# A hybrid block: the opening of the delta layers reordered, with merged gate units

### What does this kernel compute?

```python
def hybrid_mixer(h, w_in, conv_w, a_log, dt_bias, dn_out_norm, sb_q_norm, sb_k_norm,
                 w_branch_a, w_branch_b, w_out):
    b, t, _ = h.shape
    dn_qkv, dn_z, dn_b, dn_a, sb_q, sb_k, sb_v, gate_a, gate_b = split_cols(h @ w_in)
    qkv = jax.nn.silu(causal_depthwise_conv(dn_qkv, conv_w))
    q, k, v = jnp.split(qkv, 3, axis=-1)
    q = l2norm(to_heads(q, DN_HEADS, DN_HEAD_DIM))
    k = l2norm(to_heads(k, DN_HEADS, DN_HEAD_DIM))
    v = to_heads(v, DN_HEADS, DN_HEAD_DIM)
    beta = jax.nn.sigmoid(dn_b.astype(jnp.float32)).transpose(0, 2, 1)
    g = (-jnp.exp(a_log.astype(jnp.float32))
         * jax.nn.softplus(dn_a.astype(jnp.float32) + dt_bias.astype(jnp.float32))).transpose(0, 2, 1)
    o_a = gated_delta_rule_chunked(q, k, v, g, beta).transpose(0, 2, 1, 3)
    o_a = rmsnorm(o_a, dn_out_norm) * jax.nn.silu(dn_z.reshape(b, t, DN_HEADS, DN_HEAD_DIM).astype(jnp.float32))
    y_a = o_a.reshape(b, t, DN_WIDTH).astype(h.dtype) @ w_branch_a
...
    o_b = stick_breaking_attention(qb, kb, vb).transpose(0, 2, 1, 3).reshape(b, t, SB_WIDTH)
    y_b = o_b @ w_branch_b
    merged = jax.nn.sigmoid(gate_a) * y_a + jax.nn.sigmoid(gate_b) * y_b
    return merged @ w_out
...
for l in range(DEPTH):
    x = x + FFN_HALF * swiglu(rmsnorm(x, ffn1_norm[l]), ffn1_w_in[l], ffn1_w_out[l])
    x = x + hybrid_mixer(rmsnorm(x, mix_norm[l]), ...)
    x = x + FFN_HALF * swiglu(rmsnorm(x, ffn2_norm[l]), ffn2_w_in[l], ffn2_w_out[l])
```

### Which lines change?

- The gates b and a become one unit `ba` of 128 columns: two loads of 32 columns each, b at column 0 and a at column 32; each gate is read from its own partitions of the same bank. `FIRST` is reordered.
- The root of the norm is turned into a row by two transposes of the broadcast column (`root`), where ScalarE scaled the identity twice and TensorE multiplied it by ones.
- The first query's unit is copied out of its bank by ScalarE, and VectorE runs its convolution from the copy.
- The 20 transposes of the identity go; `DELTA_PLAN` gets a step of weight 2 ahead of the delta stage, and some units trade places. The unit `("ga", 3)` is cut into two halves of 128 columns.
- The convolution of the second query runs ahead of the decays, that of the first key behind the gates' sums.
- The SiLU of the next pair moves from the end of a pair to step 9 of its inversion.

```diff
@@ -207,13 +207,16 @@
 
 
 
-FIRST = [("sv", 0), ("sv", 1), ("q", 0), ("z", 0), ("b", 0), ("k", 0), ("a", 0), ("v", 0), ("q", 1)]
-B_AT, A_AT = FIRST.index(("b", 0)), FIRST.index(("a", 0))
-DELTA_BG = [pair_units(1)[1:] + [("sv", 2), ("sv", 3), ("gb", 0)], pair_units(2) + [("sq", 0), ("sk", 0)],
-            pair_units(3) + [("sq", 1), ("sk", 1), ("ga", 0)],
+FIRST = [("sv", 0), ("sv", 1), ("z", 0), ("q", 0), ("ba", 0), ("k", 0), ("v", 0), ("q", 1)]
+BA_AT = FIRST.index(("ba", 0))
+COPIED = FIRST.index(("q", 0))
+A_ROW = 32
+HALVED = (("ga", 3), ("gb", 3))
+DELTA_BG = [pair_units(1)[1:] + [("q", 2), ("sv", 2), ("sv", 3)], pair_units(2)[1:] + [("q", 3), ("sq", 0), ("sk", 0)],
+            pair_units(3)[1:] + [("gb", 0), ("sq", 1), ("sk", 1), ("ga", 0)],
             [("sq", 2), ("sk", 2), ("ga", 1), ("ga", 2), ("gb", 1), ("gb", 2)]]
 
-SB_BG = [[("ga", 3), ("gb", 3), ("gb", 3.5), ("sq", 3), ("sk", 3)], [("wa", c) for c in range(4)]]
+SB_BG = [[("ga", 3), ("ga", 3.5), ("gb", 3), ("gb", 3.5), ("sq", 3), ("sk", 3)], [("wa", c) for c in range(4)]]
 LAST = [("wb", c) for c in range(4)] + [("wo", c) for c in range(4)]
...
@@ -222,9 +225,11 @@
 WARM = 20
 PIECES = 4
 
+HEAD_WEIGHT = [2]
 FRONT_WEIGHT = [2, 2]
-DELTA_WEIGHT = [2] + [1] * 12 + [1.3, 1, 1, 1.5, 2]
+DELTA_WEIGHT = [3.5] + [1] * 12 + [1.3, 1, 1, 1.5, 2]
 SB_WEIGHT = [4, 3, 0]
+SILU_AT = 9
 
 
 def plan(units, weights):
@@ -235,8 +240,10 @@
 
 
 numbers = lambda units: [MIX1_ORDER.index(u) for u in units]
-DELTA_PLAN = sum((plan(numbers(units), (DELTA_WEIGHT if at else FRONT_WEIGHT + DELTA_WEIGHT)) for at, units in enumerate(DELTA_BG)), [])
-SB_PLAN = plan(numbers(SB_BG[0]), [3, 2, 0]) + plan(numbers(SB_BG[1]), 3 * SB_WEIGHT)
+DELTA_PLAN = sum((plan(numbers(units), (DELTA_WEIGHT if at else HEAD_WEIGHT + FRONT_WEIGHT + DELTA_WEIGHT)) for at, units in enumerate(DELTA_BG)), [])
+DELTA_EVAC = [DELTA_PLAN[0] + DELTA_PLAN[1]] + DELTA_PLAN[2:]
+DELTA_SPLIT = [[], DELTA_EVAC[0] + DELTA_EVAC[1]] + DELTA_EVAC[2:]
+SB_PLAN = plan(numbers(SB_BG[0]), [2, 1, 0]) + plan(numbers(SB_BG[1]), 3 * SB_WEIGHT)
 
 MEM_WEIGHT = {"s0": 1, "s1": 2.9, "t0": 0, f"t{M2_BATCHES - 1}": 3, f"v{M2_BATCHES - 1}": 0}
...
 
     kind, c = MIX1_ORDER[r]
-    n = 128 if kind in "ba" or (kind, int(c)) == ("gb", 3) else 256
-    start = {"q": 0, "k": D, "v": 2 * D, "z": 3 * D, "b": B_COL, "a": A_COL, "sq": SB_COL, "sk": SB_COL + D,
+    n = 128 if kind == "ba" or (kind, int(c)) in HALVED else 256
...
@@ -439,6 +447,16 @@
                     for j in range(3):
                         done = heads_loaded[k % 2] if h + j else raw_loaded[slot]
                         sp.dma_start(dst[:, :, j, h, :], src[:, :, h, j, :]).then_inc(done, 16)
+
+            def load_gates(b, k, l):
+
+                slot = k % RING
+
+                sp.wait_ge(lo_ready, RING * b + (k + 1))
+                sp.sem_inc(loads_begun, 1)
+                dst = raw[:, slot, 0:KB * P].rearrange("p (k n) -> p k n", k=KB)
+                for c0, at, done in ((B_COL, 0, raw_loaded[slot]), (A_COL, A_ROW, gates_loaded)):
+                    sp.dma_start(dst[:, :, at:at + A_ROW], cols("w_in", l, c0, A_ROW)).then_inc(done, 16)
 
             def load_pieces(b, k, l):
...
@@ -675,8 +696,9 @@
 
             def turn_row(e, bank):
 
-                pe.wait_ge(diag_ready, e + 1)
-                ins = mm(ps[:, bank, 0:S], cc("ones"), diag, start=True, stop=True)
+                pe.wait_ge(root_ready, e + 1)
+                for t in range(ST):
+                    ins = nc.tensor.transpose(ps[:, bank, t * P:(t + 1) * P], rstd[:, t:t + 1].to_broadcast([P, P]), ident)
                 ins.then_inc(row_turned, 1)
...
@@ -862,6 +884,7 @@
                         ins = mm(ps[:, 6 + i, S:2 * S], cc("ones"), sq[:, 0, i * S:(i + 1) * S], start=True, stop=True)
                     ins.then_inc(dl_pe, 1)
 
+                yield
                 pe.wait_ge(rows_dve, ROWS_DVE.at(l, "cols"))
                 front(0)
                 yield
@@ -1021,7 +1044,6 @@
                         at = (n * ST + t) * HEADS
                         ins = mm(ps[:, 7, at:at + HEADS], row[:, t * P:(t + 1) * P], ident[0:HEADS, 0:HEADS], start=True, stop=True)
                 ins.then_inc(rows_pe, 1)
-                warm(2)
                 with_units(delta(l), DELTA_PLAN, lambda r: unit1_parts(l, b, r))
                 with_units(chain(*(stick(l, c) for c in range(NPAIR))), SB_PLAN, lambda r: unit1_parts(l, b, r))
                 pe.wait_ge(sb_dve, SB_DVE.at(NPAIR * l + NPAIR - 1, "o"))
...
@@ -1339,6 +1361,8 @@
                 fn(hi[:, slot, 0:width], raw[:, slot, 0:width], ACT.Copy).then_inc(hi_ready, 1)
 
             def mix_split(b, r):
+                if r == BA_AT:
+                    act.wait_ge(gates_loaded, 16 * (b // LAYER1_TURNS) + 16)
                 split(b, r, mix1_width(r))
 
...
@@ -1368,12 +1392,9 @@
                     ins = fn(junk[:, t, :], x[:, t, :], ACT.Square, accum_out=ss[:, t:t + 1])
                 own.link(ins)
 
-            def diagonal():
-
-                own.link(rsqrt(rstd[:, 0:ST], ss[:, 0:ST], 1.0 / D))
-                for t in range(ST):
-                    ins = fn(diag[:, t * P:(t + 1) * P], ident, ACT.Copy, scale=rstd[:, t:t + 1])
-                ins.then_inc(diag_ready, 1)
+            def root():
+
+                rsqrt(rstd[:, 0:ST], ss[:, 0:ST], 1.0 / D).then_inc(root_ready, 1)
 
             def take_row(e, bank):
...
@@ -1426,6 +1447,8 @@
                             ins = fn(dst[:, t, :], v[:, t, :], ACT.Copy, scale=rstd[:, t:t + 1])
                         ins.then_inc(bank_free[bank], 1)
                         return
+                elif r == COPIED:
+                    dst = entry_q
                 elif kind in arena:
                     dst = arena[kind][:, int(2 * c):int(2 * c) + n // P, :]
                 else:
...
@@ -1447,7 +1470,6 @@
                 for buf in (kT, qT, vT, zT):
                     ins = fn(buf[:, sl, :], buf[:, sl, :], ACT.Silu)
                 ins.then_inc(fr_act, 1)
-                act.preload_act_table_set(LOGS)
 
             def pre_squares(l, c):
 
...
@@ -1497,13 +1519,17 @@
                     wv = lambda name: act.wait_ge(dl_dve, DELTA_DVE.at(g, name))
                     if c:
                         output_roots(c - 1)
-                    for _ in range(1 + 2 * (LEVELS - 1)):
+                    for at in range(1 + 2 * (LEVELS - 1)):
+                        if at == SILU_AT and c + 1 < NPAIR:
+                            silu_pair(l, c + 1)
                         yield
                     wv(f"y{LEVELS - 2}")
                     for h, rows in enumerate(ROWS):
                         ins = fn(whole[rows, :].rearrange("p (k n) -> p k n", n=P)[:, :, h * H:(h + 1) * H],
                                  y_half[rows, :].rearrange("p (k n) -> p k n", n=H), ACT.Copy)
                     ins.then_inc(dl_act, 1)
+                    if c + 1 < NPAIR:
+                        act.preload_act_table_set(LOGS)
                     yield
                     yield
                     wp("uw")
@@ -1511,9 +1537,7 @@
                     fn(w_k[:], ps[:, 5, :], ACT.Copy).then_inc(dl_act, 1)
                     wv("qdec")
                     fn(ps[:, 6:8, S:2 * S], qT[:, sl, :], ACT.Square, scale=QUERY_EPS).then_inc(dl_act, 1)
-                    if c + 1 < NPAIR:
-                        silu_pair(l, c + 1)
-                    else:
+                    if c + 1 == NPAIR:
                         pre_squares(l, 0)
                     yield
...
@@ -1613,20 +1637,20 @@
                         mix_split(b, 3)
                 evac1(l, 1)
                 mix_split(b, 4)
+                evac1(l, 2)
                 mix_split(b, 5)
-                evac1(l, 3)
+                evac1(l, COPIED)
                 mix_split(b, 6)
-                act.wait_ge(unit_done, RING * b + (B_AT + RING + 1))
-                fn(beta_r[:, :], ps[0:HEADS, B_AT % 2, 0:S], ACT.Exp, scale=-1.0).then_inc(bank_free[B_AT % 2], 1)
+                act.wait_ge(unit_done, RING * b + (BA_AT + RING + 1))
+                fn(beta_r[:, :], ps[0:HEADS, BA_AT % 2, 0:S], ACT.Exp, scale=-1.0).then_inc(rows_act, 1)
                 mix_split(b, 7)
-                mix_split(b, 8)
                 act.wait_ge(rows_dve, ROWS_DVE.at(l, "y"))
                 y, e = sq[0:HEADS, 0, 0:S], sq[0:HEADS, 0, S:2 * S]
                 own.link(fn(e, y, ACT.Abs))
                 own.link(fn(e, e, ACT.Exp, scale=-1.0))
-                fn(hcol[:, 2:3], hcol[:, 1:2], ACT.Exp)
+                fn(hcol[0:HEADS, 2:3], hcol[0:HEADS, 1:2], ACT.Exp)
                 fn(e, e, ACT.Ln, bias=1.0).then_inc(rows_act, 1)
-                mix_split(b, 9)
+                mix_split(b, len(FIRST))
                 act.wait_ge(rows_dve, ROWS_DVE.at(l, "g"))
                 fn(eg_r[:, :], g_r[:, :], ACT.Exp)
                 d = sq[0:HEADS, 1, S:2 * S]
@@ -1637,8 +1661,9 @@
                 ins.then_inc(rows_act, 1)
```

(60 more changed lines are left out.)

### What did one profiled run look like?

One profiled execution on the slowest core, in us unless ns is written; L12 is line 12 of the kernel. 1 busy time (PEld: TensorE's weight loads), 2 busy tenths in 40 slices (PEclk: granted clock), 3 DMA queues, 4 the chain that ended last, 5 costly groups with the idle time before them and its releaser, 6 DMA issues.

```text
span 2306.4 us, 41556 instructions
## 1 busy us (share of the span) xinstructions
PE 2255.9 (98%) x16573; PEld 2056.1 (89%) x16573; DVE 1067.5 (46%) x1871; ACT 1088.5 (47%) x1317; POOL 1694.4 (73%) x1340
## 2 busy tenths in 40 slices
PE   8999999999999999999999999999999999999998
PEld 7888999999988888898999998889898888898887
DVE  3334656323333333455553233334535765534766
ACT  5335444465433533464444734336654335565333
POOL 6998655556799899875564678996467997655996
PEclk9999999999999999999999999999999999999999
DMA  7554533334565555553343355565334556333663
GB/s 247 188 197 147 165 110 111 119 102 146 166 200 183 182 185 198 183 164 96 108 128 111 129 165 183 182 214 142 110 126 133 198 182 186 117 111 114 198 196 122
DMA packets 316525, 359.97 MB, mean 156 GB/s; under 512 B 20772, under 2 KB 295264, under 8 KB 316256
## 3 DMA queue, kind: packets, MB, share of 16 engines
q1 hardware_dynamic: 316026, 357.65, 48.2%
q10 hardware_dynamic: 358, 0.33, 0.0%
HBM read 356.91 MB, written 1.05 MB: 155 GB/s over the span
## 4 chain that ended last, share of the span: by engine, by line
PE 90%; DVE 5%; ACT 3%; POOL 1%; issue 1%; DMA 0%; SPq 0%; ACTq 0%; DVEq 0%
PE ps L778 23%; PE ps L589 21%; PE ps L621 17%; PE ps L626 9%; PE ps L655 4%; PE ps L908 1%; PE ps L890 1%; PE ps L1180 1%; PE ps L671 1%; POOL sb_lo L562 1%; PE ps L911 1%; PE ps L642 1%; PE ps L1232 1%; PE ps L817 1%; DVE sb_hT L1925 1%
## 5 line engine op out<-in xcount | busy, mean ns | idle before, releaser
L562 POOL TENSOR_TENSOR sb_lo<-sb_raw,sb_hi 128x512 fp32r<-128x512 f32 (+1 forms) x1336 | 1694.2, 1301 | 594.2 <-ACT sb_hi L1339 592.5
L1339 ACT ACTIVATE sb_hi<-sb_raw 128x2048 fp32r<-128x2048 f32 (+2 forms) x341 | 639.1, 1876 | 740.0 <-PE ps L626 358.6
L621 PE MATMUL ps<-sb_hT,sb_hi 128*128 128x512 f32 x1792 | 426.0, 390 | 0.0
L621 PEld LDWEIGHTS ps<-sb_hT,sb_hi 128*128 128x128 f32 x1792 | 332.7, 188 | 66.6
L778 PE MATMUL ps<-sb_hT,sb_hi 128*128 128x256 f32 x2304 | 309.0, 287 | 4.5 <-DVE sb_hT L2189 2.8
L778 PEld LDWEIGHTS ps<-sb_hT,sb_hi 128*128 128x128 f32 x2304 | 284.9, 191 | 10.6 <-DVE sb_hT L2189 3.2
L626 PEld LDWEIGHTS ps<-sb_hT,sb_lo 128*128 128x128 f32 x1792 | 229.8, 191 | 8.7
L1937 DVE TENSOR_TENSOR sb_yinv<-ps,sb_row 128x512 f32<-128x512 f32 x112 | 77.5, 692 | 337.2 <-PE ps L626 336.4
L626 PE MATMUL ps<-sb_hT,sb_lo 128*128 128x256 f32 x1792 | 232.4, 283 | 0.0
L589 PE MATMUL ps<-sb_hi,sb_o_h 128*128 128x512 f32 x560 | 219.8, 392 | 0.4 <-DVE sb_o_l L1944 0.4
L589 PE MATMUL ps<-sb_hi,sb_o_l 128*128 128x512 f32 x560 | 218.7, 390 | 0.0
(11 more groups left out here) (398 smaller groups left out, 3348.5 us busy)
## 6 DMA issues: line engine op xcount, KB each, us to landing
sb_raw<-in_ffn_w_in SPq DMA_DIRECT2D x88, 1024.0 KB, 5.1
sb_raw<-in_w_in SPq DMA_DIRECT2D x76, 1024.0 KB, 5.2
sb_raw<-in_ffn_w_out SPq DMA_DIRECT2D x44, 1024.0 KB, 5.0
sb_raw<-in_ffn_w_up SPq DMA_DIRECT2D x44, 1024.0 KB, 5.1
sb_raw<-in_ffn_w_down SPq DMA_DIRECT2D x22, 1024.0 KB, 4.9
sb_raw<-in_w_out SPq DMA_DIRECT2D x16, 1024.0 KB, 5.2
sb_raw<-in_w_branch_a SPq DMA_DIRECT2D x8, 1024.0 KB, 5.2
sb_raw<-in_w_branch_b SPq DMA_DIRECT2D x8, 1024.0 KB, 5.3
```

What stands on the lines that cost most here:

```text
L562: ins = nc.gpsimd.tensor_tensor(lo[:, slot, c], raw[:, slot, c], hi[:, slot, c].bitcast(F32), ALU.subtract)
L621: mm(ps[:, bank + i, :].rearrange("p (h n) -> p h n", h=2), wh[:, c, i * P:(i + 1) * P], hT_both[:, :, c, :], start=c == 0, stop=False, sk ...
L1339: fn(hi[:, slot, 0:width], raw[:, slot, 0:width], ACT.Copy).then_inc(hi_ready, 1)
```

### How fast was the old version?

| | us |
|---|---|
| median of 3 runs | 2310.06 (2309.27 to 2310.75) |
| the profiled execution, its time / span | 2308.6 / 2306.4 |
| TensorE matmul busy | 2255.9 (98%) |
| TensorE weight load busy (overlaps it) | 2056.1 (89%) |
| GpSimd busy | 1694.4 (73%) |
| ScalarE busy | 1088.5 (47%) |
| VectorE busy | 1067.5 (46%) |
| chain that ended last | PE 90%, DVE 5%, ACT 3%, POOL 1%, issue 1% |

### What was expected?

TensorE was taken to set the time. Work removed 10.8 us, turned root 1.6 and waits 3 summed to 15.4 us, so 2310 becomes 2295 us, range 2289 to 2303.

### What happened to the run time?

The kernel needs nearly the same time, 0.43% more.

The changed kernel took 2317.93 us (median of 5 runs, 2316.55 to 2318.67) against 2309.27 us before (5 runs, 2306.66 to 2310.75): ratio 1.0043, 95% interval 1.0033 to 1.0054. It is slower by 8.7 us, although TensorE has 88 matmuls less (16485 against 16573) and its busy sum fell from 2255.9 to 2251.8 us. The profiled execution took 2318.56 us, its span 2316.3 us.

A forecast was written before the change was run, and what follows sets the result against it.

The forecast's parts named there:

- the removal of TensorE work: Per mixer layer, 24 gate-unit matmuls (3.06 us) and 20 empty transposes (2.33 us) go: 5.4 us, 10.8 in two layers.
- hidden behind background units: Behind the delta stage's opening: SiLU, copies and convolutions moved on ScalarE and VectorE cost nothing, as TensorE is always busy.
- the 0.82 us wait before the gates' units: Opening of the delta stage: TensorE's 0.82 us wait for a convolution should go, since the query leaves its bank by copy.
- all waits together: Waits before the gate units and first inversion matmuls, less one added step without background: net 1.5 us per layer, 3 in all.
- one more step without background: First pair's 24 parts spread over more steps, leaving about one more step without background, a cost of 0.53 us.
- The turned row: Root of the norm: two transposes, 0.23 us, replace a 0.43 us ones product; 0.2 us in eight counted places, 1.6 us.
- The 1.56 us wait before the inversion: Before the first inversion matmuls: some 1.2 of 1.56 us should go, as the second query's convolution leaves the decay chain.
- its adverse case: Key's convolution behind the gate chain frees its bank late, narrow loads late: 8 to 9 us per layer, about 2313; slower 0.04.

The follow-up runs named there:

- both edits: The changed kernel with the first query's copy in a free PSUM bank instead of SBUF and the HEAD_WEIGHT 2.5 instead of 2: 2296.79 us, 0.9957 of before.

### Why was the prediction wrong?

The forecast was 2295 us, 15 us less than before, with the removal of TensorE work as its main term; measured were 2317.93 us, 8.7 us more than the 2309.27 us beside it.

**The main cause.** The first query is copied from PSUM to SBUF, and its convolution then reads both of its tensors from SBUF while GpSimd subtracts low parts all the time. One multiply-add took 1.4 to 1.5 us there instead of 0.48 us, the convolution 9.2 us instead of 3.6. The gates, the decays and the key's convolution queue behind it on VectorE, and TensorE waits for their banks, 1.89 and 5.48 us in the first mixer, and then runs 32 matmuls in 6.20 us instead of 4.09. With the copy put into PSUM and nothing else changed the kernel took 2302.0 us, 5.9 us under the kernel before beside it, where the changed kernel stood 8.7 us over: 14.6 us for the place of one copy. With the copy in SBUF and GpSimd's subtractions left out for these few us it took 2298.8 us, 9.3 us under.

The Trainium skill has this on the page "SBUF — State Buffer", section "Who interferes with whom": a VectorE instruction with two SBUF inputs contends with a GpSimd instruction that reads SBUF, one with at most one SBUF input (outside the two-port modes) does not. The traces agree: 0.48 us from PSUM under a busy GpSimd, 0.49 us from SBUF under an idle one, 1.41 to 1.53 us from SBUF under a busy one.

**The step that failed.** The prediction said that SiLU, copies and convolutions that move on ScalarE and VectorE "are hidden behind background units", and it booked the copy as a gain of the 0.82 us wait before the gates' units, and all waits together as 1.5 us less per mixer. That 0.82 us wait did go, but TensorE's waits grew by 8.5 us in the first mixer and by 7.0 us in the second. A convolution had been taken to cost the same wherever its source lies, and the units of the opening are not background: with two banks in turn, each unit needs the bank that its reader, here VectorE, has just emptied, so VectorE's delay there became TensorE's wait.

**The second cost.** The prediction allowed one more step without background, 0.53 us per mixer. Such a step is there, with a wait of 0.89 us. The plan's new weights cost more in another way: the second key's unit ended one step later than its convolution needed, and the second z unit, in the next step, found the bank still full, 2.47 us, with a lower clock behind it. One weight changed from 2 to 2.5 brought 2310.1 us, 2.2 us over the kernel before beside it instead of 8.7. This second cost, 6.5 us, is smaller than the first and adds to it: with the copy in PSUM and the new weight the kernel took 2296.8 us, 11.2 us under the one before, a gain of 19.8 us where the two alone make 21.1.

**What was right.** The terms for the work removed hold. The unit of 24 matmuls and the 20 transposes are gone, 88 matmuls in two mixers. The turned row costs 0.22 us for its two transposes, where the product took 0.43 (forecast 0.23); the chain that ended last shows it as

```profile
623.36 0.22 PE ps L701 x2
```

The 1.56 us wait before the inversion went entirely; 1.2 were forecast. With both costs mended the kernel stood 11.2 us under the one before, against 15.4 in the sum. Some 3 of the missing 4 us are waits: TensorE then waits 5.2 us in each mixer, as it did before, where the forecast took 1.5 off. Of these, 1.75 us are for the first key's convolution. They are not the price of its place behind the gates' sums alone: with GpSimd left nearly idle there, and the same order, this wait was gone. The row in which the gates are summed had also moved from PSUM to SBUF, where two operations on it took 1.27 and 1.66 us instead of 0.48 and 0.68; what putting that row or the order back would give beside the copy in PSUM was not measured.

**The other side.** The prediction gave "slower" 4%, and its adverse case was that the key's convolution, behind the gates, frees its bank too late, and with late loads about 2313 us. The wait was the right one, but the order was not its main reason: with the key's convolution put back ahead of the gates' sums alone the kernel still took 2313.9 us, 6.0 us over the one before, and no wait of TensorE in these stretches ended on a load.

**The ledger of the first mixer**, from the first matmul of its first unit (215.87 us before, 216.35 after) to the end of its last TensorE work (605.72 and 613.65): 7.4 us longer. Waits grew from 5.2 to 13.7 us, that is 8.5 more; matmuls at the lower clock cost 2.1 us behind the long wait and 1.5 behind the z unit's (2.75 and 1.11 us where 1.70 and 0.68 are usual); 5.4 us of work were removed. The sum is 6.7 us, and 0.7 is not assigned. The second mixer is 8.2 us longer. The rest of the span is 5.7 us shorter: each turned row gives 0.2 us, and what remains is not assigned. The span of the profiled execution is thus 9.9 us longer in all.

### What carries over to other kernels?

Before a tensor is copied out of PSUM to free a bank early, look at what GpSimd does while the copy is read: an instruction of VectorE with two SBUF inputs cost three times its price there, and a copy to a spare PSUM bank freed the first bank just as early. The same holds for a small scratch row that moves from PSUM to SBUF. Where units take turns on two banks, every reader of a bank can be on TensorE's path, however idle its engine looks over the span (VectorE was busy for 46% of it here). When a plan of background parts is stretched, check for each part that the bank it needs was emptied a step earlier.

### What did the runs show of the hardware that was not expected?

GpSimd's subtractions and VectorE's two-input instructions go in step: 1.37 to 1.48 us of GpSimd beside 1.41 to 1.53 us of VectorE, where VectorE alone needs 0.49. The small operations of the gates suffer likewise, although they touch only 8 partitions: the multiplication by the decay rates, 8x256, which has a single tensor as its input, took 1.27 us from SBUF under a busy GpSimd, 0.48 us from PSUM under a busy GpSimd before, and 0.34 us from SBUF with GpSimd idle.

TensorE's clock fell behind short gaps. After the 5.48 us of idleness the granted clock was 0.50, that is 1.2 GHz, in 250 to 254 us (first line, busy time by stretch of the changed kernel), and behind the 2.47 us it was 0.72 in 280 to 284 us, a mixture of the two levels:

```profile
250.00:254.00 4.00, 3.88 (x18) 3.88 (x19) 3.89 (x9) 0.00 (x0) 4.00 (x4) 0.50 0.56 198
...
280.00:284.00 4.00, 4.00 (x49) 3.71 (x48) 1.13 (x3) 0.00 (x0) 3.59 (x3) 0.72 0.81 256
```

The same gap does not always do so: with the copy in PSUM, 1.74 us of idleness were followed by 32 matmuls in 5.59 us, and with both edits 1.75 us by 4.09 us; the 2.47 us wait was followed by 12 matmuls in 2.75 us in the changed kernel and in 1.70 us with the copy in PSUM. A wait of TensorE thus cost its own length plus, in some cases, up to 2 us more.
